# An expert stage that turns its activations on VectorE in 32x32 blocks and consumes its weight units one by one

### What does this kernel compute?

```python
def moe_swiglu(h, router_w, w_gate, w_up, w_down):
    ...
    logits = (h @ router_w).astype(jnp.float32)
    top_val, top_idx = lax.top_k(logits, TOP_K)              # 2 of 8
    wts = jax.nn.softmax(top_val, axis=-1)
    gate = jnp.sum(jax.nn.one_hot(top_idx, N_EXPERTS, dtype=jnp.float32) * wts[..., None], axis=-2)

    def run(args):
        xc, gc = args
        a = jnp.einsum('nd,edf->nef', xc, w_gate)            # 1024 -> 3584 for each expert
        u = jnp.einsum('nd,edf->nef', xc, w_up)              # 1024 -> 3584
        hid = jax.nn.silu(a) * u * gc[..., None].astype(xc.dtype)
        return jnp.einsum('nef,efd->nd', hid, w_down)        # 3584 -> 1024
    ...
```

### Which lines change?

- The contraction index of each projection is dealt out differently over partitions and chunks. Weight rows are loaded as `(p k)` in place of `(k p)` (each partition takes neighbouring rows), and the activations are brought into the matching order by VectorE 32x32 block transposes: of `e_hid` into `eT`, and of `x_rows` into `sel`. The TensorE transposes `turn` and `rows_T` and ScalarE's copies of their results are gone.
- The loops over units and token groups change places: all products of one unit are made before the next, and each unit is given back as it ends. Column tile t always has columns 256t to 256t+255.
- The last half step does gate on partitions 0 to 63 and up on 64 to 127, in one go, and its loads alternate between gate and up.
- `x_rows` is loaded by 4 DMAs of 1 KB rows in place of one of 4 KB rows; `y_e` is stored by 4 DMAs in place of 12.
- The final scatter uses 24 products over 32 partitions each in place of 12 over 128.

```diff
@@ load of the weights (SyncE)
-                eg, eu = (w[0, bass.ds(i, 1)].rearrange("a (k p) n -> p (a k) n", p=P)
+                eg, eu = (w[0, bass.ds(i, 1)].rearrange("a (p k) n -> p (a k) n", k=KC)
...
-                            r = WIDE * (j - 1) + 256 * hf
-                            load_ring(k, moe_w_down[0, bass.ds(i, 1), r:r + 256, :].rearrange("a (k p) n -> p (a k) n", p=P), i, half)
+                        chunks = KC if j < STEPS else KC // 2
+                        ed = moe_w_down[0, bass.ds(i, 1), WIDE * (j - 1):WIDE * (j - 1) + chunks * P, :].rearrange("a (p m) n -> p (a m) n", m=chunks)
+                        for hf in range(chunks // 2):
+                            load_ring(k, ed[:, 2 * hf:2 * hf + 2, :], i, half)
...
-                                sp.dma_start(x_rows[0:CAPACITY, :], x_sent[bass.ds(i * CAPACITY + CAPACITY, CAPACITY), :]).then_inc(x_rows_landed, 16)
+                                for t in range(4):
+                                    sp.dma_start(x_rows[LANES * t:LANES * t + LANES, :, :],
+                                                 x_sent[bass.ds(i * CAPACITY + CAPACITY, CAPACITY), LANE_COLS * t:LANE_COLS * t + LANE_COLS]
+                                                 .rearrange("(g s) c -> s g c", g=GROUPS)).then_inc(x_rows_landed, 16)
@@ products (TensorE)
                 def project(i, k, bank):
-                    for r in range(GROUPS):
-                        for hf in range(4):
-                            if r == 0:
-                                landed_at(i, k + hf)
-                            w = ring(k + hf).rearrange("p (a b) -> p a b", a=2)
+                    for hf in range(4):
+                        landed_at(i, k + hf)
+                        w = ring(k + hf).rearrange("p (a b) -> p a b", a=2)
+                        for g in range(GROUPS):
                             for c in range(2):
                                 kk = 2 * hf + c
                                 for t in range(4):
-                                    block, g = (4 * r + t) // GROUPS, (4 * r + t) % GROUPS
-                                    last = M.matmul(flat[LANES * t:LANES * t + LANES, bank + 256 * r:bank + 256 * r + 256],
-                                                    sel[:, kk, LANES * g:LANES * g + LANES], w[:, c, 256 * block:256 * block + 256],
-                                                    start=kk == 0, stop=kk == KC - 1)
-                            if r == GROUPS - 1:
-                                last.then_inc(ring_used, 1)
+                                    last = M.matmul(psum[LANES * t:LANES * t + LANES, bank + g, 0:256], sel[:, kk, LANES * g:LANES * g + LANES],
+                                                    w[:, c, 256 * t:256 * t + 256], start=kk == 0, stop=kk == KC - 1)
+                        last.then_inc(ring_used, 1)
...
                 def down(...)
-                    for hf in range(4 if j < STEPS - 1 else 2):      # called once for each round r
+                    for hf in range(chunks // 2):
+                        landed_at(i, k + hf)
+                        for g, (bank, at) in enumerate(down_at):     # down_at = ((6, 0), (7, 0), (5, 256))
+                            if first and hf == 0 and g == GROUPS - 1:
+                                pe.wait_ge(e_hid_ready, i * STEPS + (s0 + min(j + 3, STEPS)))
+                            ...
+                        done.then_inc(ring_used, 1)
@@ order of one expert (TensorE)
                     gate(i, 8, 1)
-                    turn(i, 0)
                     up(i, 12, 1)
                     down_all(i, 16, 0)
                     gate(i, 20, 2)
-                    turn(i, 1)
                     up(i, 24, 2)
                     down_all(i, 28, 1)
-                    gate(i, 32, 3)
-                    turn(i, 2)
-                    up(i, 34, 3)
-                    down(i, 36, 2, 0, stop=False)
-                    turn(i, 3)
-                    down(i, 36, 2, 1, stop=False)
-                    down_last(i, 40, 0)
-                    down_last(i, 40, 1)
-                    if not last:
-                        rows_T(i)
-                    down(i, 36, 2, 2, stop=False)
-                    down_last(i, 40, 2)
+                    gate_up_rest(i, 32)
+                    pe.wait_ge(y_added, i * 3 + (3 * e0 + 3))
+                    down(i, 36, 2, True, False)
+                    down(i, 40, 3, False, True)
@@ VectorE
+                def rows_turned(i):
+                    dve.wait_ge(x_rows_landed, i * 64 + 64 * ((EXPERTS - 1) * half + 1))
+                    V.transpose(sel[:, :, :].rearrange("p k (g s) -> p g k s", g=GROUPS),
+                                x_rows[:, :, :].rearrange("p g (a k) -> p g k a", k=KC)).then_inc(sel_ready, 1)
...
                     if j < STEPS - 1:
-                        V.tensor_tensor(e_hid[:, :], e_silu[:, :], flat[:, UP:UP + GROUPS * 256], ALU.mult).then_inc(e_hid_ready, 1)
+                        V.tensor_tensor(e_hid[:, :, :], e_silu[:, :, :], psum[:, UP:UP + GROUPS, 0:256], ALU.mult).then_inc(e_hid_ready, 1)
+                        dve.wait_ge(e_hid_ready, i * STEPS + (n + 2))
+                        V.transpose(eT[:, j, :, :, :], e_hid[:, :, :].rearrange("p g (a m) -> p g m a", m=KC)).then_inc(eT_ready, 1)
@@ last scatter (TensorE)
+                            for t in range(4):
+                                rows = slice(LANES * t, LANES * t + LANES)
+                                last = M.matmul(psum[:, 4 * c + t, 0:256], spread[rows, g, c * P:(c + 1) * P], y_e[rows, g, :],
+                                                start=g == 0, stop=g == GROUPS - 1)
```

More of the change, by code:

```diff
@@ L411, in expert_units @@
                 for j in range(STEPS + 1):
-                    if j < STEPS:
+                    if j < STEPS - 1:
                         for w in (eg, eu):
-                            for hf in range(4 if j < STEPS - 1 else 2):
[L415 to L419, removed]
+                            for hf in range(4):
+                                load_ring(k, w[:, 2 * hf:2 * hf + 2, WIDE * j:WIDE * j + WIDE], i, half)
+                                k += 1
+                    elif j < STEPS:
+                        for hf in range(2):
+                            for w in (eg, eu):
+                                load_ring(k, w[:, 4 * hf:4 * hf + 4, WIDE * j:D_E], i, half)
                                 k += 1
                     if j:
-                        for hf in range(4 if j < STEPS else 2):
-                            r = WIDE * (j - 1) + 256 * hf
-                            load_ring(k, moe_w_down[0, bass.ds(i, 1), r:r + 256, :].rearrange("a (k p) n -> p (a k) n", p=P), i, half)
+                        chunks = KC if j < STEPS else KC // 2
+                        ed = moe_w_down[0, bass.ds(i, 1), WIDE * (j - 1):WIDE * (j - 1) + chunks * P, :].rearrange("a (p m) n -> p (a m) n", m=chunks)
+                        for hf in range(chunks // 2):
+                            load_ring(k, ed[:, 2 * hf:2 * hf + 2, :], i, half)
                             k += 1
@@ L568, in expert_rows @@
                 if half:
-                    pool.wait_ge(x_rows_landed, 16 * (EXPERTS - 1) * half)
+                    pool.wait_ge(x_rows_landed, 64 * (EXPERTS - 1) * half)
                     pool.wait_ge(h_combined, 4 * half)
@@ L576, in expert_rows @@
                 nc.gpsimd.memset(y_back[:, :, :, :], 0.0).then_inc(y_back_zero, 1)
[L577 to L580, removed]
+                if half:
                     pool.wait_ge(spreadT_done, 2 * half)
                 pool.wait_ge(gated_ready, half + 1)
[L583 to L586, removed]
+                for t in range(4):
+                    last = nc.gpsimd.tensor_copy(placed[:, :, :, LANES * t:LANES * t + LANES], gated[:, :, :].rearrange("p a (g s) -> p a g s", g=GROUPS))
                 last.then_inc(placed_ready, 1)
                 pool.wait_ge(y_back_zero, half + 1)
-                pool.wait_ge(y_stored, 16 * 4 * GROUPS * (EXPERTS - 1) * (half + 1))
+                pool.wait_ge(y_stored, 64 * (EXPERTS - 1) * (half + 1))
                 for t in range(TT):
@@ L846, in silu @@
                     if j < STEPS - 1:
-                        nc.scalar.activation(e_silu[:, :], flat[:, GATE:GATE + GROUPS * 256], ACT.Silu).then_inc(e_silu_ready, 1)
+                        nc.scalar.activation(e_silu[:, :, :], psum[:, GATE:GATE + GROUPS, 0:256], ACT.Silu).then_inc(e_silu_ready, 1)
                     else:
[L849 to L855, removed]
+                        nc.scalar.activation(e_silu[64:128, :, :], psum[0:64, GATE:GATE + GROUPS, 0:256], ACT.Silu).then_inc(e_silu_ready, 1)
                 def expert(i, half):
-                    silu(i, 0)
-                    for j in range(1, STEPS):
+                    for j in range(STEPS):
                         silu(i, j)
-                        turned(i, j - 1)
```

(115 more changed lines are left out.)

111 lines of the change are left out of this document (38 added, 73 removed).

### What does the profiler show before the change?

One profiled execution on the slowest core, in us unless ns is written; L12 is line 12 of the kernel. 1 busy time (PEld: TensorE's weight loads), 2 busy tenths in 40 slices (PEclk: granted clock), 3 DMA queues, 4 the chain that ended last, 5 costly groups with the idle time before them and its releaser, 6 DMA issues.

```text
span 1536.0 us, 43559 instructions
## 1 busy us (share of the span) xinstructions
PE 1498.5 (98%) x20646; PEld 1084.5 (71%) x20646; DVE 405.8 (26%) x434; ACT 359.0 (23%) x416; POOL 84.7 (6%) x114
## 2 busy tenths in 40 slices
PE   7999899999999989999999999999999999999997
PEld 6999789999889988665665665665655655555654
DVE  4565754543546573000000000000000000000013
ACT  4656543443465652000000000000000000000001
POOL 2010310000101030200000000000000000000100
PEclk9999999999999999999999999999999999999999
DMA  9763376564656337999999999999999999999992
GB/s 331 235 218 126 112 225 227 166 202 158 223 181 216 131 117 299 382 401 362 383 402 400 371 402 407 379 395 408 371 394 408 373 395 407 373 396 408 395 391 111
DMA packets 175987, 471.56 MB, mean 307 GB/s; under 512 B 9038, under 2 KB 64998, under 8 KB 175809
## 3 DMA queue, kind: packets, MB, share of 16 engines
q1 hardware_dynamic: 170352, 449.45, 78.5%
q0 software_dynamic: 5456, 19.34, 3.9%
HBM read 459.99 MB, written 9.04 MB: 305 GB/s over the span
## 4 chain that ended last, share of the span: by engine, by line
PE 93%; DVE 2%; DMA 2%; POOL 1%; ACT 1%; issue 1%; SPq 0%; DVEq 0%; POOLq 0%
PE psum L1693 32%; PE psum L1758 18%; PE psum L283 10%; PE psum L285 10%; PE psum L284 10%; PE psum L1710 5%; DMA deep<-in_moe_w_gate 1%; PE psum L1736 1%; POOL gates L544 1%; PE psum L1427 0%; DMA gain<-in_norm_g 0%; PE psum L1675 0%; PE psum L1787 0%; SPq L394 0%; PE psum L1476 0%
## 5 line engine op out<-in xcount | busy, mean ns | idle before, releaser
L1693 PE MATMUL psum<-deep,sel 128*32 128x256 f32 x6144 | 345.5, 381 | 2.6 <-DMA deep<-in_moe_w_gate 2.6
L1693 PEld LDWEIGHTS psum<-deep,sel 128*32 128x32 f32 x6144 | 197.9, 110 | 136.2 <-issue 4.5
L283 PE MATMUL psum<-xT_hi,w_hi 128*128 128x256 f32 (+1 forms) x800 | 227.6, 285 | 7.7 <-DVE xT_lo L921 7.7
L273 DVE TENSOR_TENSOR w_lo<-raw,w_hi 128x2048 fp32r<-128x2048 f32 (+3 forms) x88 | 197.8, 2253 | 109.4 <-ACT w_hi L266 109.2
L284 PE MATMUL psum<-xT_lo,w_hi 128*128 128x256 f32 (+1 forms) x800 | 225.2, 282 | 0.0
L285 PE MATMUL psum<-xT_hi,w_lo 128*128 128x256 f32 (+1 forms) x800 | 225.2, 282 | 0.0
L266 ACT ACTIVATE w_hi<-raw 128x2048 fp32r<-128x2048 f32 (+3 forms) x88 | 163.5, 1861 | 76.0 <-PE psum L285 64.5
L1693 PE MATMUL psum<-raw,sel 128*32 128x256 f32 x3072 | 174.6, 379 | 1.1 <-DVE sel L1191 1.1
L1758 PE MATMUL psum<-raw,eT 128*32 128x256 f32 x3072 | 168.7, 379 | 0.0
L283 PEld LDWEIGHTS psum<-xT_hi,w_hi 128*128 128x128 f32 (+1 forms) x800 | 151.7, 190 | 9.7 <-DVE xT_lo L921 8.4
L847 ACT ACTIVATE e_silu<-psum 128x768 f32<-128x768 f32 x24 | 19.5, 811 | 585.9 <-PE psum L1693 585.9
(11 more groups left out here) (292 smaller groups left out, 1230.0 us busy)
## 6 DMA issues: line engine op xcount, KB each, us to landing
deep<-in_moe_w_up SPq DMA_DIRECT2D x80, 1024.0 KB, 18.6
deep<-in_moe_w_gate SPq DMA_DIRECT2D x64, 1024.0 KB, 16.8
raw<-in_moe_w_down SPq DMA_DIRECT2D x64, 1024.0 KB, 18.3
raw<-in_moe_w_gate SPq DMA_DIRECT2D x48, 1024.0 KB, 18.5
deep<-in_moe_w_down SPq DMA_DIRECT2D x48, 1024.0 KB, 15.3
raw<-in_w_in SPq DMA_DIRECT2D x36, 1024.0 KB, 6.5
raw<-in_moe_w_up SPq DMA_DIRECT2D x32, 1024.0 KB, 18.1
raw<-in_ffn_w_gate SPq DMA_DIRECT2D x10, 1024.0 KB, 5.4
```

What stands on the lines that cost most here:

```text
L273: nc.vector.tensor_tensor(w_lo[0:parts, u % SPLIT, 0:n], raw[0:parts, u % RAW, 0:n], w_hi[0:parts, u % SPLIT, 0:n].bitcast(F32), ALU.subtr ...
L283: nc.tensor.matmul(o, lhs[0], rhs[0], start=start, stop=False)
L1693: last = M.matmul(flat[LANES * t:LANES * t + LANES, bank + 256 * r:bank + 256 * r + 256], sel[:, kk, LANES * g:LANES * g + LANES], w[:, c, ...
```

### What were the times without the change?

| what | value |
|---|---|
| time, median of 3 runs (lowest, highest) | 1538.62 us (1537.07, 1538.92) |
| the profiled execution: its time, its span | 1537.77 us, 1536.0 us |
| PE busy | 1498.5 us, 98% of the span |
| PEld, DVE, ACT, POOL busy | 1084.5, 405.8, 359.0, 84.7 us |
| chain that ended last, by engine | PE 93%, DVE 2%, DMA 2% |
| chain, gate/up product (L1693), down product (L1758), last gate/up step (L1710) | 32%, 18%, 5% |
| GB/s in the 40 slices of the expert stage (page, part 2) | 362 to 408 once it runs |
| HBM read, written | 459.99 MB, 9.04 MB |

### Did it help?

New time over old: 0.994, so faster.

The changed kernel takes 1528.01 us (1526.13 to 1531.53, 6 runs), the kernel before 1537.84 us (1535.39 to 1539.03, 6 runs): ratio 0.994, 95% interval 0.993 to 0.995. It is about 10 us faster; 27 us were forecast, and the range ended at 1501 on one side and 1530 on the other. The profiled execution took 1526.13 us, with a span of 1523.8 us.

The account below looks back on a forecast made before the run. It took the expert stage as bound by both TensorE and DMA, with the DMA setting the end of the products: 1538.6 - 26 (products' end) - 2 (scatter) = 1511 us, 8 times in 10 between 1501 and 1530.

Parts of the forecast that it names:

- The DMA's rate: Expert stage: from about 612 us, 348 MB of loads move at 396 GB/s.
- TensorE's transposes are 4.5 us an expert and go away: Expert stage on TensorE: transposes of hidden values and rows fill 4.5 us of each 113.33 us expert; the change removes them.
- The stall of 0.7 us: First down unit of an expert: its third bank waits for silu and product of the half step, about 0.7 us.
- The stage is bound twice, and the DMA sets the end: Expert stage: TensorE never idles and DMA engines are full; the DMA ends the products near 1495 us, 26 us earlier.
- The hole behind the stage's start is filled some 4 us earlier: Start of the expert stage: unit-by-unit release fills the DMA hole (share 0.32) some 4 us earlier.
- Loads end near 1491 us: End of the expert stage's loads: 348 MB from about 612 us at 396 GB/s end near 1491 us.
- The last two units then need 3 to 5 us more: End of the expert stage: after the loads end, products of the last two units take 3 to 5 us more.
- Releasing units one by one shortens the way: End of the expert stage: unit-by-unit release shortens the way from last landing to last product; before, 1506 to 1521 us.
- The scatter may halve, 2 us: Final scatter: its 5.45 us may halve if row tiles overlap, saving 2 us.
- The way to the other side: Expert stage loads: new row order slows full DMA engines to 375 GB/s, kernel about 1556 us; chance of slower 0.08.

### Why was the prediction right in direction and too large in size?

The main cause of the measured outcome: after the change the DMA engines alone pace the expert stage. They were full before (share 1.02 at 392 GB/s from 620 to 1490 us) and are full after (1.02 at 398 GB/s), so the same bytes take nearly the same time. The change takes 4.5 us of TensorE work out of each expert, 35 us in all, and TensorE does run an expert in 108.8 instead of 113.3 us while the ring holds weights. In the fourth expert it has caught up with the loads, and from there on it waits for them. With half of the down weights' bytes left out, the same kernel took 1503.8 instead of 1528.0 us: 24 us of TensorE's new slack lie idle. The DMA's rate was forecast well; what failed are the terms for the stage's start and its end, and a small one for the scatter.

Two things had to come together for the 10 us. With dead transposes put back on TensorE, the changed kernel took 1536.7 us, which is not to be told from the kernel before. With the old row order of the weights, it took 1535.0 us, 3 us under the kernel before. TensorE's shorter work makes room, and the 8 KB pieces of the down weights let the DMA use 7 us of it. The two effects overlap, so they do not add up. The other order of the loops also closes a hole that the kernel before had at the end of its first expert (238 GB/s from 710 to 720 us, 406 now), 1.7 MB or 4 us of loading; that this belongs to the gain is read from the trace and was not tested alone.

Point by point:

- "TensorE's transposes are 4.5 us an expert and go away": right, 108.8 us an expert. The stall of 0.7 us that was counted against it did not occur: the wait in the down product is for the hidden values of the step ahead of the half step, which had long ended.
- "The stage is bound twice, and the DMA sets the end": right, and shown by the run with half of the down weights' bytes left out, 1503.8 us.
- "The hole behind the stage's start is filled some 4 us earlier": wrong. The earlier release did what was forecast (the first unit is given back 4.3 us after the first product and no longer 8.0), but the first product comes 3.8 us later, so the first weight load after the full ring is issued at 617.14 us, against 617.09 before. The cause is the first gather, which now reads every eighth column as weights and takes 7.85 instead of 3.72 us on TensorE. With this gather alone put right, the first weight load was issued at 612.83 us and the kernel took 1523.1 us, 5.0 us less. The forecast had the layout of this gather in its diff and left it out of the sum. The share of 0.32 from 610 to 615 us, from which the hole was read, also hides its width: from 613 us on the DMA moved token rows, and no weight load was issued before 617.09 us.
- "Loads end near 1491 us": they ended near 1496. The rate was right (398 against an assumed 396 GB/s); the five microseconds are those of the late start.
- "The last two units then need 3 to 5 us more": this is the step that failed most. From the end of the loads to the last product it took 1509.5 - 1496 = 13.5 us, nearly the 15 us of before. TensorE waited for a unit of the last half step until 1487.6 us and had 22 us of products left then: 5.4 for the rest of that step, 0.8 for the scatter's transposes, 15.7 for the last six units. TensorE uses up a unit in 2.6 us, and the last six units landed 2.5 us apart, from 1489.9 to 1502.3 us. So TensorE never made its last wait good, and its lag is that of this wait and not one unit: 7.2 us behind the last landing. The other 6 us lie between 1496 us, when the DMA share had fallen to about one half, and that landing; the forecast took the two for one point.
- "Releasing units one by one shortens the way": hardly. Released at the end of each group of two or four units, the kernel took 1529.7 us, 1.7 us more, which is within what runs of one kernel differ by.
- "The scatter may halve, 2 us": it did (2.87 for 5.45 us), and brought 0.4 us, because VectorE's adds and norm, 7 us in a row, fill the tail.
- The way to the other side, a slower DMA by the new row order, was looked at in the right place with the wrong sign: in the down matrices the order makes pieces of 8 KB. These moved at 422 GB/s where 4 KB pieces moved at 408. (The 1556 us given for that way should be 1560 by the forecast's own terms: 348 MB take 49 us longer at 375 than at 396 GB/s.)

On these pieces, the Trainium skill ("DMA: Bandwidth & Descriptors", section "Why small descriptors are slow (HBM only)") says that every packet carries a fixed overhead of about 3 cycles beside one for each 32 bytes. By that page, an estimate of the difference between 4 and 8 KB is 1%; the direction agrees with this trace, whose difference is 3%, and the measurement decides.

Three terms make up nearly all of the 17 us between the forecast and the result: 5 us of late loads, 9.5 us at the end (13.5 in place of 4), and 1.6 us of the scatter.

What stays open: why engines run partly dry at the half step (share 0.94 at 347 GB/s from 1010 to 1022 us). With these units in 4 KB pieces the kernel took 1523.2 us, 4.8 us less, about what the faster pieces explain, and the holes turned up elsewhere. Also open is a trough that both kernels have in nearly every expert, at full share: 306 GB/s from 750 to 760 us in the changed kernel, 337 in the kernel before. It comes with the loads of the next expert's rows, but leaving these out was not tried. Nor were the new order of the loops, the half step that does gate and up at once, and the row loads in 1 KB pieces tried by themselves.

### What carries over to other kernels?

When TensorE is 98% busy and the DMA share is 1.02 in the same stretch, work taken from TensorE buys only what separates the two paces; find the second one by a run that leaves bytes out before counting the first. A change of layout is also a change of DMA pieces and of stationary reads: go through every load and every weight read that it touches, also the one that runs once, if the ring is full while it runs. For the end of a stream, take the consumer's last wait and add all its work from there.

### What did the runs show of the hardware?

- Piece length still matters above 2 KB: with the DMA engines full, 8 KB pieces moved at 422 GB/s and 4 KB pieces at 408, and 2 KB pieces in the kernel before at 385 to 389 (673 to 678, 790 to 795 and 903 to 908 us).
- A TensorE weight load of 128x128 floats takes 192 ns from neighbouring columns and 336 ns from every eighth. The Trainium skill ("SBUF — State Buffer", section "Door 1: The DMA port swizzle (why `[64,N]` ≈ `[32,N]`)") says that SBUF is read in lines of 16 bytes and that each access to a new line is penalised; a step of 32 bytes makes every float a new line. The trace agrees with that page, with 336 against 192 ns.
- A wait costs more than itself. In the changed kernel TensorE waits for weights until 1138.6 us, idle for 3.3 of the ten microseconds from 1130; their granted clock is 0.90 and that of the next ten 0.93, and the 192 records that follow take 11.9 us instead of the 10.4 us of undisturbed experts.
- VectorE's block transpose of 128x768 floats with strided reading took 1.63 us, twice ScalarE's copy of the same size before (0.81 us). It never showed in the chain, as its result is needed 10 us or more later.

```profile
L1231 DVE STREAM_TRANSPOSE eT<-e_hid 128x768 f32<-128x768 f32 x23 | 37.5, 1628 | 0.8
```
